# Down projection of a hybrid encoder layer: four weight sums per feature tile made on GpSimd instead of VectorE

## The chip, the cores and the metric

The kernel runs on one core of one Trainium2 chip. Its time is the device time of one execution in microseconds; the kernel before took 1054.2 us (median of 3 runs, 1054.15 to 1054.25). The core has five instruction queues that run side by side and meet only at semaphores: TensorE (PE, with its weight loads shown apart as PEld), VectorE (DVE), ScalarE (ACT), GpSimd (POOL) and SyncE (SP), which here only issues DMAs.

## The reference, cut to what matters

One layer: a mixer (attention beside an mLSTM), then a convolutional feed-forward block, all in float32, for 1024 tokens of width 1024.

```
u = causal_dwconv(rmsnorm(x) @ w_up, w_conv, b_conv)      # width 2 * 2816
gate, up = split(u)
x = x + (silu(gate) * up) @ w_down                        # 2816 -> 1024
return rmsnorm(x, final_g)
```

The change lies in the last product, `act @ w_down`: (1024 x 2816) times (2816 x 1024).

## The kernel before, in words

Every float32 matrix product is made of three products of float32r parts: each operand is split into a rounded part `hi` (an ACT copy) and a rest `lo = x - hi` (a DVE subtraction of two SBUF tiles), and TensorE sums hi*hi, hi*lo and lo*hi.

The down product is, on top of that, a Strassen-Winograd scheme: `act` and `w_down` are cut into 2 x 2 blocks (A11 to A22 for the activation, B11 to B22 for the weights), and seven block products replace eight. Their order is `DOWN_ORDER = (1, 2, 6, 7, 5, 4, 3)`. Each block product sums over 11 feature tiles k of 128 features (`KT = 11`), so the stage is 77 steps; step n is product number n // 11 of that order and feature tile n % 11. One step (`down_high`, `down_low`, `down` in the code) is

- ACT: two `d_hi` copies 128x512, of the activation tile and of the weight tile (L1091);
- DVE: two `d_lo` subtractions 128x512 (L1667);
- PE: 12 matmuls, four token blocks times three parts (L2133 to L2136).

The split tiles lie in a ring of four steps (`RING = 4`), so ACT and DVE can be at most about three steps ahead of PE. A finished block product is added to the rows of x by four DVE additions from PSUM (`y_add`, L1745), which stand in the DVE queue behind steps 5 to 8 of the following product.

The scheme needs sums of blocks. Of the activation: S1 to S4; of the weights: T1 = B12 - B11, T2 = B22 - T1, T3 = T2 - B11, T4 = B21 - T2. Each is one 128x512 subtraction or addition of two SBUF tiles for each of the 11 feature tiles, 44 of the S kind and 44 of the T kind, all on DVE (`down_sum`, L1661). The table `SUMS` says beside which product they are made, and `SUM_AHEAD = 2` puts them into the DVE queue two steps before the step that uses them: T1 and T2 two steps ahead of product 2, S1 and S2 of product 6, T3 and S3 of product 7, T4 of product 4, S4 of product 3. Within a step the queue reads low, sum, low, sum, and behind it a `y_add` where there is one.

All loads stand in the one SP queue. For product 2 the tiles come through a ring of three (`STREAM_RING`, L545 and L546): the load of tile k waits until DVE has split tile k - 3. With each goes one pair of tiles of A21 and A22 (L537, L538). The tiles of B21 for k = 0 to 5 (L554) are loaded once product 2 is split, the other five while product 7 runs.

GpSimd runs masks, a few scalings of the attention and the mLSTM gate (L714, L720) and small DMAs; after 309.3 us of the span it has nothing left to do.

Of the kernel before, what the change touches and what calls it, by code (L numbers as in the profile page):

```python
# [5 lines left out]
ALU = mybir.AluOpType  # L6
# [8 lines left out]
NK = D // P  # L15
# [39 lines left out]
KT = FT // 2  # L55
# [26 lines left out]
    return 32 * times * A21_GROUP.count(A21_GROUP[k])  # L82


SUMS = {2: ("T1", "T2"), 6: ("S1", "S2"), 7: ("T3", "S3"), 4: ("T4",), 3: ("S4",)}
SUM_COUNT = {}
for _p in DOWN_ORDER:
    for _k in range(KT):
        for _name in SUMS.get(_p, ()):
            SUM_COUNT[(_name, _k)] = len(SUM_COUNT) + 1  # L90
SUM_AHEAD = 2
SQUARED = ((0, 0), (1, 1), (1, 0), (0, 1))

# [65 lines left out]
def hymba_kernel(nc, x, norm1_g, w_in, b_in, w_qk_conv, b_qk_conv, attn_sinks, g_att_out, g_ml_out,  # L159
# [13 lines left out]
    with ExitStack() as ctx:  # L173
# [149 lines left out]
        def column(name, n, k=1):  # L323
# [6 lines left out]
        bank = [pz[0][:, 0:HALF], pz[0][:, HALF:], pz[1][:, 0:HALF], pz[1][:, HALF:]] + [p[:, :] for p in pd]  # L330


        names = """table_loaded gain_loaded gain_turned gain_ready vec_loaded vec_turned vec_ready
            small_loaded gate_w_loaded const_made mem_made
            x_squared x_rooted x_rstd x_scaled x_turned h_hi_made h_lo_made
            gate_w_cleared gate_w_spread z_hi_made z_split z_done z_evac
# [11 lines left out]
            t_step t_hi_made t_lo_made wa_hi_made wa_made sum_step ws_hi_made ws_made product_done  # L348
            u11_copied u11_added u21_copied u21_added u22_copied u22_added u12_copied
            conv_first conv_tap silu_made act_made  # L350
            down_summed down_hi_made down_split down_used down_done y_added x1_loaded final_g_loaded
            x2_squared x2_mean x2_rooted x2_rstd y_made y_stored""".split()
        s = {n: sem(n) for n in names}
        tile_loaded = [sem(f"tile_loaded{i}") for i in range(NT)]
# [271 lines left out]
        def _(pool):  # L626
# [90 lines left out]
            for i in range(NT):  # L717
# [2 lines left out]
                nc.gpsimd.tensor_tensor(z[:, MV:MV + 4, i * P:(i + 1) * P], ml_t[:, i % 2, :, :],  # L720
                                        ml_gate[:, i % 2, :, :], ALU.mult).then_inc(s["ml_kept"], 1)


        @block.scalar
        def _(act):
# [35 lines left out]
            def z_keep(b):  # L761

                act.wait_ge(s["z_done"], b + 1)
                src = pz[b % 2]
                if b == 0:
                    act.wait_ge(s["const_made"], 8)
                    act.wait_ge(s["small_loaded"], 48)
                    nc.scalar.activation(row_a[0:ML_HEADS, :], src[0:ML_HEADS, :], ACT.Identity,
                                         bias=gate_b[0:ML_HEADS, :]).then_inc(s["gi_ready"], 1)
                    nc.scalar.activation(row_b[32:36, :], src[32:36, :], ACT.Identity,  # L770
                                         bias=gate_b[32:36, :]).then_inc(s["z_evac"], 1)
                    return
# [294 lines left out]
            def down_high(n):  # L1067
# [8 lines left out]
                if p in (3, 4, 5, 6, 7):  # L1076
                    act.wait_ge(s["down_summed"], SUM_COUNT[({6: "S2", 7: "S3", 5: "S2", 4: "T4", 3: "S4"}[p], k)])
# [95 lines left out]
        def _(dve):  # L1173
# [42 lines left out]

            def vectors():

                dve.wait_ge(s["vec_turned"], 3)
                nc.vector.tensor_copy(vec[:, NK:VEC_A], bank[4][:, NK:VEC_A])  # L1220
                nc.vector.tensor_copy(vec[:, VEC_A:VEC_A + VEC_B], bank[5][:, 0:VEC_B])
                nc.vector.tensor_copy(vec[:, VEC_A + VEC_B:VECS], bank[6][:, 0:VEC_C]).then_inc(s["vec_ready"], 1)
# [404 lines left out]
                    .then_inc(s["act_made"], 1)  # L1627

            def down_sum(name, k):
                if name == "T1":  # L1630
                    g = B12_GROUP[k]
                    dve.wait_ge(b12_loaded[g], (16 if g < 2 else 0) + 32 * B12_GROUP.count(g))
                    args = (b12[k], b12[k], b11[k], ALU.subtract)
                elif name == "T2":
                    dve.wait_ge(s["down_summed"], SUM_COUNT[("T1", k)])
                    args = (b22[k], b22[k], b12[k], ALU.subtract)
                elif name == "S1":
                    dve.wait_ge(a21_loaded[A21_GROUP[k]], a21_total(k, 1))
                    args = (a21[k], a21[k], a22[k], ALU.add)
                elif name == "S2":  # L1640
                    dve.wait_ge(s["down_summed"], SUM_COUNT[("S1", k)])
                    args = (a11[k], a21[k], a11[k], ALU.subtract)
                elif name == "S3":
                    dve.wait_ge(s["down_summed"], SUM_COUNT[("S2", k)])
                    if k >= 2:
                        dve.wait_ge(s["down_split"], 2 * down_step(7, k - 2) + 1)
                    args = (s3[k % 2], a22[k], a11[k], ALU.subtract)
                elif name == "T3":
                    args = (b11[k], b22[k], b11[k], ALU.subtract)
                else:  # L1650
                    if name == "S4":
                        dve.wait_ge(a21_loaded[A21_GROUP[k]], a21_total(k, 2))
                    elif k < 6:
                        u = k % STREAM_RING
                        dve.wait_ge(stream_loaded[u], 32 * len(range(u, KT, STREAM_RING)) + 32)
                    else:
                        dve.wait_ge(tile_loaded[0], 16 + 32 + 16 * (KT - 6))
                    args = (a21[k], a21[k], a11[k], ALU.subtract) if name == "S4" else \
                        (b21[k], b21[k], b22[k], ALU.subtract)
# [118 lines left out]
        def _(pe):  # L1778
# [402 lines left out]
```

## Time and profile before

| | |
|---|---|
| median of 3 runs | 1054.2 us |
| the profiled execution, its own time | 1054.37 us |
| its span, from the first to the last instruction | 1052.6 us |
| PE / DVE / ACT / POOL busy | 1024.2 / 728.0 / 500.2 / 74.4 us |
| granted TensorE clock, mean of the span | 0.994 |

The up projection gives way to the down stage at about 834 us of the span; PE's last matmul ends at about 1046 us. A row of the trace names the engine, the line of the kernel, the operation, the tile written and the tiles read. Tile names leave out numbers: `d_hi` and `d_lo` are the split parts, `a`, `a_raw` and `s` activation tiles, `b` and `b_raw` weight tiles. "PE busy" counts matmuls from start to modelled end, and they overlap; whether PE really runs without holes is better read from the number of matmuls in a stretch.

### The profile page before, as it was taken

What the parts mean: (1) busy time and instruction counts of PE and PEld (TensorE: products, weight loads), DVE (VectorE), ACT (ScalarE), POOL (GpSimd) and SP (SyncE); (2) the same over time, 40 slices, a digit from 0 to 9 for tenths busy, and PEclk for the clock granted to TensorE, in tenths of its full rate; (3) what the DMA queues carried; (4) which work ended last, traced back from release to release, by engine and by line L of the source; (5) the groups of instructions that cost most, each with busy time, mean ns of one, the idle gap of its engine ahead of it and who ended that gap; (6) DMA issues with size and microseconds to landing.
All of it is one profiled execution on the core that took longest, in us unless ns stands there. A gap on an engine that the chain in (4) does not pass through costs nothing.

```text
span 1052.6 us, 13256 instructions
## 1 busy us (share of the span) xinstructions
PE 1024.2 (97%) x4933; PEld 845.9 (80%) x4933; DVE 728.0 (69%) x1153; ACT 500.2 (48%) x939; POOL 74.4 (7%) x80
## 2 busy tenths in 40 slices
PE   5999999999989999799999999999999999999997
PEld 4888888888778888688888888888888887888886
DVE  5352555641675567898778777777787778996796
ACT  7632445443653324465445445454454634444564
POOL 5020222220330000000000000000000000000000
PEclk9999999999999999899999999999999999999999
DMA  7126111110242224233223122231230998125104
GB/s 223 43 73 149 40 31 30 40 41 21 62 140 81 80 80 140 60 101 115 66 81 100 60 94 88 80 100 60 81 101 21 362 391 306 59 86 186 58 1 161
DMA packets 108640, 107.75 MB, mean 102 GB/s; under 512 B 13330, under 2 KB 81032, under 8 KB 108576
## 3 DMA queue, kind: packets, MB, share of 16 engines
q1 hardware_dynamic: 107040, 103.56, 31.1%
q0 software_dynamic: 1536, 3.34, 1.3%
q8 instruction: 39, 0.64, 0.3%
q14 instruction: 25, 0.20, 0.1%
HBM read 86.93 MB, written 19.96 MB: 102 GB/s over the span
## 4 chain that ended last, share of the span: by engine, by line
PE 91%; DVE 4%; ACT 2%; DMA 2%; issue 1%; SPq 0%; DVEq 0%; POOL 0%; ACTq 0%; POOLq 0%
PE pz L1815 19%; PE pz L2112 7%; PE pz L2113 7%; PE pz L2114 7%; PE pd L2112 6%; PE pd L2114 6%; PE pd L2113 6%; PE pd L2136 4%; PE pd L2133 4%; PE pd L2135 4%; PE pd L2043 3%; PE pd L2041 3%; PE pd L2042 3%; PE pz L2133 3%; PE pz L2136 3%; PE pz L2135 3%
## 5 line engine op out<-in xcount | busy, mean ns | idle before, releaser
L1016 ACT ACTIVATE ws_hi<-raw 128x512 fp32r<-128x512 f32 x88 | 52.9, 626 | 107.8 <-PE pz L2114 52.1
L1815 PE MATMUL pz<-h_hi,w_hi 128*128 128x512 f32 x304 | 99.2, 399 | 2.6 <-DVE h_lo L1203 2.6
L2112 PE MATMUL pz<-ht_hi,ws_hi 128*128 128x512 f32 x240 | 94.7, 395 | 5.3 <-DVE u L1597 5.3
L1815 PE MATMUL pz<-h_lo,w_hi 128*128 128x512 f32 x304 | 96.8, 391 | 0.0
L1815 PE MATMUL pz<-h_hi,w_lo 128*128 128x512 f32 x304 | 96.3, 390 | 0.0
L2113 PE MATMUL pz<-ht_lo,ws_hi 128*128 128x512 f32 x240 | 94.5, 394 | 0.0
L2114 PE MATMUL pz<-ht_hi,ws_lo 128*128 128x512 f32 x240 | 94.3, 393 | 0.0
L2112 PE MATMUL pd<-ht_hi,ws_hi 128*128 128x512 f32 x200 | 77.8, 389 | 0.0
L2113 PE MATMUL pd<-ht_lo,ws_hi 128*128 128x512 f32 x200 | 77.8, 389 | 0.0
L2114 PE MATMUL pd<-ht_hi,ws_lo 128*128 128x512 f32 x200 | 77.8, 389 | 0.0
L1620 DVE SCALAR_TENSOR_TENSOR gate<-u,vec,gate 128x1023 f32<-128x1023 f32 (+1 forms) x44 | 56.5, 1284 | 20.0 <-ACT gate L1058 19.2
L1815 PEld LDWEIGHTS pz<-h_hi,w_hi 128*128 128x128 f32 x304 | 55.4, 188 | 14.6 <-DVE h_lo L1203 2.4
L1815 PEld LDWEIGHTS pz<-h_hi,w_lo 128*128 128x128 f32 x304 | 57.1, 188 | 12.5
L1815 PEld LDWEIGHTS pz<-h_lo,w_hi 128*128 128x128 f32 x304 | 57.1, 188 | 11.7
L1590 DVE TENSOR_TENSOR ws_lo<-raw,ws_hi 128x512 fp32r<-128x512 f32 x88 | 58.6, 687 | 0.9 <-ACT ws_hi L1016 0.9
L2112 PEld LDWEIGHTS pz<-ht_hi,ws_hi 128*128 128x128 f32 x240 | 45.7, 191 | 15.4 <-DVE ws_lo L1590 5.7
L1620 DVE SCALAR_TENSOR_TENSOR lift<-u,vec,lift 128x1023 f32<-128x1023 f32 (+1 forms) x44 | 56.2, 1278 | 0.1
L1209 DVE TENSOR_TENSOR w_lo<-raw,w_hi 128x1024 fp32r<-128x1024 f32 x19 | 23.2, 1222 | 45.3 <-ACT w_hi L756 45.3
L756 ACT ACTIVATE w_hi<-raw 128x1024 fp32r<-128x1024 f32 x19 | 20.1, 1057 | 71.5 <-PE pz L1815 70.3
L2114 PEld LDWEIGHTS pz<-ht_hi,ws_lo 128*128 128x128 f32 x240 | 45.8, 191 | 9.7
L2113 PEld LDWEIGHTS pz<-ht_lo,ws_hi 128*128 128x128 f32 x240 | 45.8, 191 | 9.5
L1091 ACT ACTIVATE d_hi<-a 128x512 fp32r<-128x512 f32 x44 | 27.8, 631 | 53.8 <-PE pd L2136 25.0
(297 smaller groups left out, 2495.7 us busy)
## 6 DMA issues: line engine op xcount, KB each, us to landing
raw<-in_w_up SPq DMA_DIRECT2D x48, 512.0 KB, 4.8
b<-in_w_down SPq DMA_DIRECT2D x49, 256.0 KB, 7.2
act_rows<-gate SPq DMA_DIRECT2D x22, 512.0 KB, 2.7
a<-act_rows SPq DMA_DIRECT2D x44, 256.0 KB, 5.4
raw<-in_w_in SPq DMA_DIRECT2D x14, 512.0 KB, 3.7
x_in<-in_x SPq DMA_DIRECT2D x8, 512.0 KB, 6.0
x_again<-in_x SPq DMA_DIRECT2D x8, 512.0 KB, 4.1
b_raw<-in_w_down SPq DMA_DIRECT2D x14, 256.0 KB, 6.3
```

What stands on the lines that cost most here:

```text
L1016: nc.scalar.activation(ws_hi[m][:, :, :], summand(p, i), ACT.Copy).then_inc(s["ws_hi_made"], 1)
L1590: nc.vector.tensor_tensor(ws_lo[m][:, :, :], summand(p, i), ws_hi[m][:, :, :].bitcast(F32), ALU.subtract)\
L1620: nc.vector.scalar_tensor_tensor(out=dst[:, back:], in0=src[:, 0:S - back], scalar=w, in1=dst[:, back:], op0=ALU.mult, op1=ALU.add).then_i ...
L1815: ins = mm(dst[:, h * HALF:(h + 1) * HALF], w[:, c], v[:, h * HALF:(h + 1) * HALF], start=first, stop=last)
L2041: mm(bank[4 + n % 4], mix_hi[u][:, k, :], wo_hi[:, k, c], start=k == 0, stop=False)
L2042: mm(bank[4 + n % 4], mix_hi[u][:, k, :], wo_lo[:, k, c], start=False, stop=False)
L2112: mm(dst, wh[:, k, :], xh[:, k, :], start=begins and k == 0, stop=False, skip_group_check=not begins)
L2113: mm(dst, wh[:, k, :], xl[:, k, :], start=False, stop=False, skip_group_check=not begins)
L2114: ins = mm(dst, wl[:, k, :], xh[:, k, :], start=False, stop=k == KH - 1, skip_group_check=not begins)
L2133: mm(dst, d_hi[m, 0][:, c], d_hi[m, 1][:, :], start=begins and k == 0, stop=False, skip_group_check=not begins)
L2135: mm(dst, d_hi[m, 0][:, c], d_lo[m, 1][:, :], start=False, stop=False, skip_group_check=not begins)
L2136: ins = mm(dst, d_lo[m, 0][:, c], d_hi[m, 1][:, :], start=False, stop=k == KT - 1, skip_group_check=not begins)
```

## The change

The T sums leave the DVE queue and are put at the end of the GpSimd queue, in the order T1(0), T2(0), T1(1), T2(1), ..., T2(10), then T3(0) to T3(10), then T4(0) to T4(10). Each is the same operation on the same tiles. They are counted in a semaphore of their own (`weights_summed`), and the `d_hi` copies that read such a tile wait for it. Two pairs of semaphores at the start of the kernel are merged to make room for it; the waits there ask for the same events as before.

```
-SUMS = {2: ("T1", "T2"), 6: ("S1", "S2"), 7: ("T3", "S3"), 4: ("T4",), 3: ("S4",)}
+SUMS = {6: ("S1", "S2"), 7: ("S3",), 3: ("S4",)}
...
+            def weight_sum(name, k):
+                if name == "T1":
+                    g = B12_GROUP[k]
+                    pool.wait_ge(tile_loaded[A11_GROUP[k]], 16 + 32 * A11_GROUP.count(A11_GROUP[k]))
+                    pool.wait_ge(b12_loaded[g], (16 if g < 2 else 0) + 32 * B12_GROUP.count(g))
+                    dst, x, y = b12[k], b12[k], b11[k]
+                elif name == "T2":
+                    pool.wait_ge(s["weights_summed"], WEIGHT_SUM_COUNT[("T1", k)])
+                    dst, x, y = b22[k], b22[k], b12[k]
+                elif name == "T3":
+                    pool.wait_ge(s["down_split"], 2 * down_step(1, k) + 2)
+                    pool.wait_ge(s["weights_summed"], WEIGHT_SUM_COUNT[("T2", k)])
+                    dst, x, y = b11[k], b22[k], b11[k]
+                else:
+                    if k < 6:
+                        u = k % STREAM_RING
+                        pool.wait_ge(stream_loaded[u], 32 * len(range(u, KT, STREAM_RING)) + 32)
+                    else:
+                        pool.wait_ge(tile_loaded[0], 16 + 32 + 16 * (KT - 6))
+                    dst, x, y = b21[k], b21[k], b22[k]
+                nc.gpsimd.tensor_tensor(dst[:, :], x[:, :], y[:, :], ALU.subtract).then_inc(s["weights_summed"], 1)
+
+            for k in range(KT):
+                weight_sum("T1", k)
+                weight_sum("T2", k)
+            for k in range(KT):
+                weight_sum("T3", k)
+            for k in range(KT):
+                weight_sum("T4", k)
...
+                if p in (4, 5, 6, 7):
+                    act.wait_ge(s["weights_summed"],
+                                WEIGHT_SUM_COUNT[({6: "T2", 7: "T3", 5: "T1", 4: "T4"}[p], k)])
```

The DVE queue before, at steps 14 and 15 (tiles 3 and 4 of product 2; `b_5_136`, `b_5_147` are the tiles of T1(5) and T2(5)):

```order
L1667 TENSOR_TENSOR d_lo_0_192<-a_raw_175,d_hi_0_191 128x512
L1661 TENSOR_TENSOR b_5_136<-b_5_136,b_5_125 128x512
L1667 TENSOR_TENSOR d_lo_1_194<-b_raw_178,d_hi_1_193 128x512
L1661 TENSOR_TENSOR b_5_147<-b_5_147,b_5_136 128x512
L1667 TENSOR_TENSOR d_lo_0_196<-a_raw_176,d_hi_0_195 128x512
L1661 TENSOR_TENSOR b_6_137<-b_6_137,b_6_126 128x512
L1667 TENSOR_TENSOR d_lo_1_198<-b_raw_179,d_hi_1_197 128x512
L1661 TENSOR_TENSOR b_6_148<-b_6_148,b_6_137 128x512
```

The same two steps and the next one in the DVE queue now, with the `y_add` behind step 16:

```order
L1691 TENSOR_TENSOR d_lo_0_192<-a_raw_175,d_hi_0_191 128x512
L1691 TENSOR_TENSOR d_lo_1_194<-b_raw_178,d_hi_1_193 128x512
L1691 TENSOR_TENSOR d_lo_0_196<-a_raw_176,d_hi_0_195 128x512
L1691 TENSOR_TENSOR d_lo_1_198<-b_raw_179,d_hi_1_197 128x512
L1691 TENSOR_TENSOR d_lo_0_184<-a_raw_177,d_hi_0_183 128x512
L1691 TENSOR_TENSOR d_lo_1_186<-b_raw_180,d_hi_1_185 128x512
L1769 TENSOR_TENSOR x_whole_243<-x_whole_243,pd 128x512
```

The four sums between the splits are gone; a step of product 2 is two DVE operations instead of four.

The GpSimd queue now, at the change from T2 to T3 and from T3 to T4, with what each waits for (before, the queue ended with L720's eight operations):

```order
L748 TENSOR_TENSOR b_10_141<-b_10_141,b_10_130 128x512 [waits b12_loaded2,tile_loaded5]
L748 TENSOR_TENSOR b_10_152<-b_10_152,b_10_141 128x512 [waits weights_summed]
L748 TENSOR_TENSOR b_0_120<-b_0_142,b_0_120 128x512 [waits weights_summed,down_split]
L748 TENSOR_TENSOR b_1_121<-b_1_143,b_1_121 128x512 [waits weights_summed,down_split]
...
L748 TENSOR_TENSOR b_10_130<-b_10_152,b_10_130 128x512 [waits weights_summed,down_split]
L748 TENSOR_TENSOR a_raw_175<-a_raw_175,b_0_142 128x512 [waits stream_loaded0]
L748 TENSOR_TENSOR a_raw_176<-a_raw_176,b_1_143 128x512 [waits stream_loaded1]
```

T3 asks only for splits of product 1 and for T2, which are long past by then, so the 33 sums T1 to T3 follow each other as fast as GpSimd makes them; T4(0) to T4(5) follow as soon as B21's tiles have landed.

## Rows read from the trace of the kernel before

**Rows 1.** Page, part 1: busy us of each engine, share of the span, instructions.
```profile
PE 1024.2 (97%) x4933; PEld 845.9 (80%) x4933; DVE 728.0 (69%) x1153; ACT 500.2 (48%) x939; POOL 74.4 (7%) x80
```
**Rows 2.** Busy time by stretch: length, PE, PEld, DVE, ACT, POOL, clock, DMA share, GB/s.
```profile
860.00:890.00 30.00, 28.69 (x124) 22.49 (x123) 22.41 (x38) 9.23 (x16) 0.00 (x0) 1.00 1.03 373
890.00:920.00 30.00, 30.00 (x133) 24.55 (x132) 30.00 (x51) 13.85 (x24) 0.00 (x0) 1.00 0.17 56
950.00:980.00 30.00, 30.00 (x135) 24.82 (x134) 17.97 (x29) 12.69 (x22) 0.00 (x0) 1.00 0.60 192
```
**Rows 3.** Waits from 871 to 893 us: us in total, times, longest.
```profile
ACT d_hi L1091 <- DMA b_raw<-in_w_down: 19.4, 8, 8.3
PEld pz L2133 <- DVE d_lo L1667: 3.3, 5, 1.7
PE pz L2133 <- DVE d_lo L1667: 1.3, 1, 1.3
```
**Rows 4.** Chain that ended last, 870 to 897 us: start us, us, what.
```profile
871.65 0.69 DVE d_lo L1667
872.34 0.60 DVE b L1661
872.94 0.61 DVE d_lo L1667
...
873.60 0.50 PE pz L2133
...
882.08 0.40 PE pz L2133
...
882.95 0.23 PE pz L2133
...
891.03 0.47 PE pz L2133
```
**Rows 5.** Timeline of ACT, 863 to 878 us: start, us, instruction, [idle before].
```profile
870.98 0.63 ACT L1091 ACTIVATE d_hi<-a_raw 128x512 fp32r<-128x512 f32 x1 [8.32 <-DMA b_raw<-in_w_down]
...
873.69 0.63 ACT L1091 ACTIVATE d_hi<-a_raw 128x512 fp32r<-128x512 f32 x1 [1.56 <-DMA b_raw<-in_w_down]
...
876.36 0.63 ACT L1091 ACTIVATE d_hi<-a_raw 128x512 fp32r<-128x512 f32 x1 [1.52 <-DMA b_raw<-in_w_down]
```
**Rows 6.** Groups of DVE, 800 to 1053 us, the sums of weight tiles.
```profile
L1661 DVE TENSOR_TENSOR b<-b,b 128x512 f32<-128x512 f32 x38 | 26.4, 693 | 0.0
```
**Rows 7.** Timeline of POOL: the same kind of operation in earlier stages.
```profile
194.95 1.99 POOL L714 TENSOR_TENSOR probs<-probs,inv 128x512 f32<-128x512 f32 x1 [5.62 <-DVE inv L1332]
...
273.69 1.28 POOL L720 TENSOR_TENSOR z<-ml_t,ml_gate 128x512 f32<-128x512 f32 x1 [38.72 <-DVE ml_t L1447]
```
**Rows 8.** DVE beside those two, and the line L1279: ns min/median/max.
```profile
194.78 1.25 DVE L1271 SCALAR_TENSOR_TENSOR qk_acc<-z,vec,qk_acc 128x1022 f32<-128x1022 f32 x1
195.95 2.06 DVE L1279 SCALAR_TENSOR_TENSOR q_inter<-q_inter,z 128x1024 f32<-128x1024 f32 x1
...
274.69 1.35 DVE L1352 SCALAR_TENSOR_TENSOR wo_lo<-raw,vec,wo_hi 128x1024 fp32r<-128x1024 f32 x1 [1.09 <-ACT wo_hi L851]
...
L1279 DVE SCALAR_TENSOR_TENSOR q_inter<-q_inter,z x2: 2062/2064/2067, 181.6 to 196.0; 128x1024 f32<-128x1024 f32 x2
```
**Rows 9.** Timeline of DVE, 878 to 883 us: a y_add and what follows.
```profile
879.44 0.68 DVE L1745 TENSOR_TENSOR x_whole<-x_whole,pd 128x512 f32<-128x512 f32 x1
880.04 0.69 DVE L1667 TENSOR_TENSOR d_lo<-a_raw,d_hi 128x512 fp32r<-128x512 f32 x1
```
**Rows 10.** Lines L531 and L554: issue ns, first and last start us; us to landing.
```profile
L531 SPq DMA_DIRECT2D b<-in_w_down x11: 430/555/1416, 827.4 to 840.7; - x11
...
DMA to landing us min/median/max: 8.0/9.2/10.2
...
L554 SPq DMA_DIRECT2D b_raw<-in_w_down x3: 430/430/431, 894.7 to 895.7; - x3
...
DMA to landing us min/median/max: 2.6/3.7/6.3
```

More of the change, by code:

```diff
@@ L90 @@
             SUM_COUNT[(_name, _k)] = len(SUM_COUNT) + 1
+WEIGHT_SUM_COUNT = {}
+for _names in (("T1", "T2"), ("T3",), ("T4",)):
+    for _k in range(KT):
+        for _name in _names:
+            WEIGHT_SUM_COUNT[(_name, _k)] = len(WEIGHT_SUM_COUNT) + 1
 SUM_AHEAD = 2
@@ L330, in hymba_kernel @@
         bank = [pz[0][:, 0:HALF], pz[0][:, HALF:], pz[1][:, 0:HALF], pz[1][:, HALF:]] + [p[:, :] for p in pd]
-        names = """table_loaded gain_loaded gain_turned gain_ready vec_loaded vec_turned vec_ready
+        names = """table_loaded gain_loaded vec_loaded vec_turned vec_ready
             small_loaded gate_w_loaded const_made mem_made
@@ L350, in hymba_kernel @@
             conv_first conv_tap silu_made act_made
-            down_summed down_hi_made down_split down_used down_done y_added x1_loaded final_g_loaded
+            down_summed weights_summed down_hi_made down_split down_used down_done y_added x1_loaded final_g_loaded
             x2_squared x2_mean x2_rooted x2_rstd y_made y_stored""".split()
@@ L743, in h_high @@
                 if n == 0:
-                    act.wait_ge(s["gain_ready"], 1)
+                    act.wait_ge(s["vec_ready"], 1)
                 act.wait_ge(s["x_turned"], n + 1)
@@ L773, in z_keep @@
                 j = b - 1
-                act.wait_ge(s["vec_ready"], 1)
+                act.wait_ge(s["vec_ready"], 2)
                 if j == MO:
@@ L1075, in down_high @@
                     act.wait_ge(a21_loaded[A21_GROUP[k]], a21_total(k, 2))
-                if p in (3, 4, 5, 6, 7):
-                    act.wait_ge(s["down_summed"], SUM_COUNT[({6: "S2", 7: "S3", 5: "S2", 4: "T4", 3: "S4"}[p], k)])
+                if p in (3, 5, 6, 7):
+                    act.wait_ge(s["down_summed"], SUM_COUNT[({6: "S2", 7: "S3", 5: "S2", 3: "S4"}[p], k)])
+                if p == 4:
+                    act.wait_ge(a21_loaded[A21_GROUP[k]], a21_total(k, 1))
+                if p in (4, 5, 6, 7):
+                    act.wait_ge(s["weights_summed"],
+                                WEIGHT_SUM_COUNT[({6: "T2", 7: "T3", 5: "T1", 4: "T4"}[p], k)])
                 if n == 1:
@@ L1180, in after @@
                 dve.wait_ge(s["dve_step"], steps[0])
-            dve.wait_ge(s["gain_turned"], 1)
-            nc.vector.tensor_copy(vec[:, 0:NK], bank[7][:, 0:NK]).then_inc(s["gain_ready"], 1)
+            dve.wait_ge(s["vec_turned"], 1)
+            nc.vector.tensor_copy(vec[:, 0:NK], bank[7][:, 0:NK]).then_inc(s["vec_ready"], 1)
             def spread_gates():
@@ L1217, in vectors @@
             def vectors():
-                dve.wait_ge(s["vec_turned"], 3)
+                dve.wait_ge(s["vec_turned"], 4)
                 nc.vector.tensor_copy(vec[:, NK:VEC_A], bank[4][:, NK:VEC_A])
@@ L1629, in down_sum @@
             def down_sum(name, k):
[L1630 to L1637, printed above, removed]
+                if name == "S1":
                     dve.wait_ge(a21_loaded[A21_GROUP[k]], a21_total(k, 1))
@@ L1647, in down_sum @@
                     args = (s3[k % 2], a22[k], a11[k], ALU.subtract)
-                elif name == "T3":
-                    args = (b11[k], b22[k], b11[k], ALU.subtract)
-                else:
[L1651 to L1659, printed above, removed]
+                else:
+                    dve.wait_ge(a21_loaded[A21_GROUP[k]], a21_total(k, 2))
+                    args = (a21[k], a21[k], a11[k], ALU.subtract)
                 dst, x, y, op = args
@@ L1783, in _ @@
             pe.wait_ge(s["gain_loaded"], 16)
-            nc.tensor.transpose(bank[7][:, 0:NK], vec_rows[0:NK, 0, :], ident[0:NK, 0:NK]).then_inc(s["gain_turned"], 1)
+            nc.tensor.transpose(bank[7][:, 0:NK], vec_rows[0:NK, 0, :], ident[0:NK, 0:NK]).then_inc(s["vec_turned"], 1)
             def turn_x(i, features):
@@ L1789, in turn_x @@
                     if i == 0 and k == NK - 1:
-                        pe.wait_ge(s["gain_ready"], 1)
+                        pe.wait_ge(s["vec_ready"], 1)
                     if i == NT // 2 and k >= 6:
```

## The prediction

> **What bounds the kernel now.** I read the page first: PE is busy for 97% of the span, DVE for 69%, POOL for 7% [rows 1]. So a change off PE can only matter where PE has holes, or where it makes new ones. The table by stretch shows where: in the down stage PE starts 133 to 135 matmuls in 30 us wherever it is fed, that is 30 / 133 x 12 = 2.71 us for a step of 12; only from 860 to 890 us are there 124, nine or ten fewer, about 2.1 us of hole [rows 2]. From 890 to 920 us DVE is busy for all of 30 us, and yet PE has no hole: DVE just keeps up there. From 950 us on DVE has 12 us in 30 to spare, and PE is still full.
>
> The waits say what the hole is: PE and its weight loads wait for DVE's lows, five times, and ACT waits 19.4 us for the stream's tiles [rows 3]. The chain shows one hole at step 14, where the tile lands at 870.98 and PE starts at 873.60, with a weight sum of 0.60 us between the two lows; and then four steps whose first matmul takes 0.40 to 0.47 us instead of 0.23 [rows 4], about 0.9 us together. Those four have a y_add behind them: four DVE operations and a y_add at 0.60 us each, by the starts 879.44 and 880.04 [rows 9], are 3.0 us against 2.71. Tiles meanwhile arrive every 2.67 to 2.71 us [rows 5], with the DMA engines full [rows 2]: that pace stays, whatever DVE does.
>
> **What the sums cost now and then.** Removed are 44 DVE operations of 0.69 us that follow each other at 0.60 [rows 4, 6]. Most are hidden: those of T3 and T4 stand where PE never waits. What they leave if GpSimd were free of side effects: the 0.60 of step 14 and the 0.9 of the four steps, together -1.5 us. The rest of step 14's hole is the late tile and stays.
>
> Added are 44 operations on GpSimd. One such operation of 128x512 takes 1.28 us where DVE stands still as it begins [rows 7]. Beside DVE the trace shows more: at 194.95 POOL's operation took 1.99 us, waiting behind DVE's L1271; and the next DVE operation, L1279, took 2.06 us where its neighbour of the same kind and length took 1.25 [rows 7, 8]. Both instances of L1279 did (2062 and 2067 ns). Both L1271 and L1279 read two SBUF tiles, and so do the lows and the S sums of the down stage. So I read: the two engines take turns, each for a whole turn, and one POOL turn stops DVE by 2.06 - 1.25 = 0.81 us, while the sum it replaces took DVE 0.60. The bounds of that price: almost nothing (at 274.69 DVE's L1352 came late into POOL's operation and took 1.35, 0.10 more than L1271's 1.25 [rows 8]) and the whole 1.28. I take 0.81, the row where DVE's next operation stood waiting, since in this stage one nearly always does.
>
> The Trainium skill, page "SBUF — State Buffer", section "SBUF: two separate sides", says that GpSimd and a DVE operation with two SBUF inputs hold the shared pair of ports as an exclusive lock for the whole instruction. The turns of the trace agree with it; the length does not quite, 0.81 of 1.28 us, and the measurement decides; with the whole instruction the sum would be that of the rival "whole instruction" below.
>
> **Where the turns fall.** B12's tiles are issued from 827.4 to 840.7 us and land about 9.2 us later [rows 10]: T1(0) can begin near 837, the next four pairs near 842, the rest near 850. From 842 on GpSimd has 31 sums up to T3(10), at 1.28 us with DVE idle and 0.60 + 0.81 = 1.41 beside it: 40 to 44 us, so T1 and T2 end near 870 and T3 near 882 to 886.
>
> - Up to step 13 the ring is full: ACT waits for PE, three steps ahead, and with 2 us for the copies and lows some 6 us are left, so a low that is 0.81 late hides in that. The first two sums meet the convolution's last taps and the last gate product, at most 2 x 0.81 later; behind that product stands SP's last store and all loads of product 2, but the DMA engines have 8 to 10 us of transfers queued there [rows 10], so the order and the pace of the landings hold. I put both at nothing; without that cover it would be up to 1.6 us.
> - Step 14: the low behind the landing finds POOL part way through a turn, half of 0.81 on average, and the second low behind a full turn of 0.81 instead of a sum of 0.60: 0.40 + 0.21 = +0.6 (bounds: -0.6 without turns, +1.0 with two full ones).
> - Steps 15 to 19, while T3 runs: two lows and two turns, 2 x 1.41 = 2.82 us against PE's 2.71, +0.11 for about five steps, +0.5, in place of the 0.9 above: -0.4. The y_adds read one operand from PSUM; I let them run beside POOL's turn. If they wait too, up to 1 us more.
> - Product 6, the dear place. Here DVE needs 4 x 0.60 = 2.40 of each 2.71 us, 0.31 to spare. Product 2's last tile arrives at about 870.98 + 7 x 2.68 = 889.7, its lows end 0.65 + 3 x 0.60 later, at 892.2; PE gets to that step at 873.6 + 0.6 + 0.5 + 7 x 2.71 = 893.7: DVE leads by 1.5 us. B21's tiles are issued around 893.4 to 895.7 and land 3.7 us later [rows 10], at 897 to 899; lead by then 1.5 + 2 x 0.31 = 2.1. Now T4(0) to T4(5) run, six turns of 0.81, 4.9 us, in 6 x 1.41 = 8.5 us or 3.1 steps, which give 1.0 of spare: 2.1 + 1.0 - 4.9 = -1.8, so PE waits about 2.0 us. The four y_add steps right behind are 3.0 against 2.71, 4 x 0.29 = 1.2; before, the lead paid that, now only some 0.4 has grown back: +0.8.
> - Product 7 loses T3 on DVE (1.80 a step), the lead returns. T4(6) to T4(10) come after 949.4 + 3.7, in product 5, where DVE is idle 40% of the time [rows 2]: nothing. As waits: T3 is wanted some 8 us before PE's step 33, 893.7 + 12 x 2.71 - 8 = 918, and is done by 886; T4 before step 55, at 978, and is done by 960: ACT should not wait for GpSimd.
>
> Sum: +0.6 - 0.4 + 2.0 + 0.8 = +3.0 us. PE runs without holes behind it, so nothing takes it back. The profiled execution took 1054.4, 0.2 above the median of the runs; from the median, 1057.2 us.
>
> **Rivals.**
> - *No turns that matter* (not slower): GpSimd gets the ports only when DVE pauses, or a plain subtraction doesn't contend. For it: no row has a plain TENSOR_TENSOR of DVE beside POOL, only its three-operand form. Against it: between L1271 and L1279 DVE did not pause, and POOL got in. It gives the -1.5 alone: 1052.7. It decides from there that DVE's lows stay at 0.69 us beside POOL.
> - *Turns, but paid from the lead:* each costs DVE 0.5 net, because starts overlap (0.69 long, 0.60 apart), T4 then costs 6 x 0.5 = 3.0 against 3.1 of lead, and what is left is +0.6 - 0.4 and the 0.8: 1055.2.
> - *The whole instruction* blocks (1.28): step 14 +1.3; T3 at 2 x 1.88 = 3.76 a step, 1.05 too much for six steps, +6.3, less the 0.9; T4 6 x 1.28 - 3.1 = +4.6; y_adds +0.8: together +12, 1066.
> - *The late tile comes earlier:* product 2's first splits end 0.6 us sooner, the ring's loads go out sooner, and the rest of step 14's hole (1.3 - 0.6) shrinks too: -2.2, 1052.0. Against it: the DMA engines are full, and the landing stands behind loads that were issued before.
>
> **How the numbers follow.** About 0.2%, 2.1 us, is what can be told from no change. Forecast 0.55 (its own range 1055.5 to 1061.5; 0.50 of it slower, 0.05 within); no turns 0.13 (0.10 within, 0.03 faster); paid from the lead 0.18 (0.12 within, 0.06 slower); whole instruction 0.11 (slower); earlier tile 0.03 (faster). Together faster 0.06, same 0.27, slower 0.67. The range runs from the no-turns case at 1052.7 to 1063.5, part of the way to the dearest.
>
> **What would show it.** Right: POOL operations of 1.3 to 1.9 us from 842 to 886 and around 897 to 907; lows and S sums beside them of about 1.4 to 1.5 us instead of 0.69, normal elsewhere; no stretched first matmuls in steps 17 to 20; a PE hole of some 2 us between 898 and 908, where there was none, with DVE named as the releaser. Wrong: lows at 0.69 us beside POOL; or ACT waiting for a weight sum of GpSimd; or holes that lie in product 2 instead of product 6.

## The result, and the profile after

The changed kernel is slower: 1068.97 us as the median of five runs (1066.52 to 1071.53) against 1054.2 us (1052.36 to 1054.42) for the kernel before, a ratio of 1.0147 with a 95% interval of 1.0136 to 1.0158. That is 14.8 us. The forecast was 1057.2 us with a range up to 1063.5: the sign was right, the size was not, and the range was missed. The profiled execution is the slowest of the five (1071.53 us), so the counts below add up to some 17 us and not to 14.8.

The profile of that execution (span 1069.8 us) gives the engines and the group of the new line, in the same columns as [rows 1] and [rows 6]:

```profile
PE 1029.8 (96%) x4933; PEld 846.5 (79%) x4933; DVE 746.7 (70%) x1109; ACT 500.4 (47%) x939; POOL 157.2 (15%) x124
...
L748 POOL TENSOR_TENSOR b<-b,b 128x512 f32<-128x512 f32 x38 | 63.8, 1705 | 568.2 <-DMA b<-in_w_down 567.4
```

DVE has 44 instructions fewer and is busy for 18.7 us more than in [rows 1]: what stays on DVE became slower. And a sum on GpSimd takes 1705 ns, not the 1.28 us of [rows 7].

By stretch, columns as in [rows 2], each stretch 10 us long:

```profile
845.00:855.00 10.00, 5.80 (x24) 4.35 (x24) 10.00 (x6) 2.30 (x4) 9.84 (x6) 1.00 1.01 351
...
875.00:885.00 10.00, 8.86 (x37) 6.34 (x36) 10.00 (x7) 3.33 (x6) 9.92 (x7) 1.00 0.87 298
...
925.00:935.00 10.00, 7.36 (x22) 5.53 (x21) 10.00 (x14) 3.46 (x6) 3.56 (x3) 0.71 0.00 0
```

Two columns tell it. In PE's count, 44 to 46 matmuls in 10 us means that PE is fed; here are 24, then 36 or 37 in each of the four stretches up to 895 us, and then again a hole at 925 us. In DVE's count, six or seven instructions in 10 us without a pause are 1.4 to 1.7 us each, where the kernel before had up to 18. Over 845 to 945 us PE starts 369 matmuls, in the kernel before 448; 79 matmuls at 2.71 / 12 = 0.226 us are 17.8 us, against the 17.2 us by which the spans differ. So the whole loss lies in these 100 us: 50 matmuls up to 905 us, beside T1 to T3, and 29 behind it, beside T4(0) to T4(5).

DVE's timeline shows how (start, us, what; in brackets the idle time before and who ended it), first in the kernel before, then in the changed one, at the same place:

```profile
836.20 2.60 DVE L1620 SCALAR_TENSOR_TENSOR gate<-u,vec,gate 128x1023 f32<-128x1023 f32 x2 [1.33 <-ACT gate L1058]
...
841.84 0.69 DVE L1667 TENSOR_TENSOR d_lo<-b,d_hi 128x512 fp32r<-128x512 f32 x1
...
844.17 0.69 DVE L1667 TENSOR_TENSOR d_lo<-b,d_hi 128x512 fp32r<-128x512 f32 x1
```

```profile
836.11 3.52 DVE L1660 SCALAR_TENSOR_TENSOR gate<-u,vec,gate 128x1023 f32<-128x1023 f32 x2 [1.33 <-ACT gate L1093]
...
844.82 1.75 DVE L1691 TENSOR_TENSOR d_lo<-b,d_hi 128x512 fp32r<-128x512 f32 x1
846.49 2.31 DVE L1666 TENSOR_TENSOR gate<-gate,lift 128x1024 f32<-128x1024 f32 x1
...
850.41 1.75 DVE L1691 TENSOR_TENSOR d_lo<-b,d_hi 128x512 fp32r<-128x512 f32 x1
852.09 1.77 DVE L1691 TENSOR_TENSOR d_lo<-a,d_hi 128x512 fp32r<-128x512 f32 x1
853.78 1.78 DVE L1691 TENSOR_TENSOR d_lo<-b,d_hi 128x512 fp32r<-128x512 f32 x1
```

A low now takes 1.75 to 1.78 us, and the starts 850.41, 852.09 and 853.78 lie 1.69 us apart (1.70 on the mean of the 23 spacings from 848.72 to 887.78) instead of 0.60: one turn of GpSimd costs DVE 1.10 us. The taps and the gate product meet turns as well (3.52 against 2.60, 2.31 against 1.22), and the delays add up: the lows of step 4 end at 846.57 instead of 842.53, those of step 5 at 852.16 instead of 844.86. PE's timeline at the first matmuls of steps 4 and 5 in the kernel before:

```profile
844.92 0.39 PE L2133 MATMUL pd<-d_hi,d_hi 128*128 128x512 f32 x1
...
847.64 0.39 PE L2133 MATMUL pd<-d_hi,d_hi 128*128 128x512 f32 x1
```

And in the changed one at those of steps 4, 5 and 6, with the three holes that come of it; below it a piece of the chain of waits behind them:

```profile
846.62 0.50 PE L2157 MATMUL pd<-d_hi,d_hi 128*128 128x512 f32 x1 [1.63 <-DVE d_lo L1691]
...
852.22 0.50 PE L2157 MATMUL pd<-d_hi,d_hi 128*128 128x512 f32 x1 [2.57 <-DVE d_lo L1691]
...
855.61 0.50 PE L2157 MATMUL pd<-d_hi,d_hi 128*128 128x512 f32 x1 [0.38 <-DVE d_lo L1691]
```

```profile
848.80 36.40 DVE d_lo L1691 x22
```

The chain runs through 22 lows in a row; at 1.70 us from start to start two of them are 3.4 us, for a step that takes PE 2.71. So DVE is the bound from step 5 on, not only near step 14. On GpSimd's side the sums follow each other all the while, 52.93 / 31 = 1.71 us each:

```profile
842.88 52.93 POOL L748 TENSOR_TENSOR b<-b,b 128x512 f32<-128x512 f32 x31 [2.09 <-DMA b<-in_w_down]
```

T4 is a second story. The timelines of GpSimd, then of DVE at the y_add in question:

```profile
909.64 13.84 POOL L748 TENSOR_TENSOR a_raw<-a_raw,b 128x512 f32<-128x512 f32 x3 [13.83 <-DMA b_raw<-in_w_down]
923.45 5.11 POOL L748 TENSOR_TENSOR b_raw<-b_raw,b 128x512 f32<-128x512 f32 x3
```

```profile
918.25 0.68 DVE L1685 TENSOR_TENSOR a<-a,a 128x512 f32<-128x512 f32 x1
918.85 0.68 DVE L1769 TENSOR_TENSOR x_whole<-x_whole,pz 128x512 f32<-128x512 f32 x1
919.45 1.19 DVE L1691 TENSOR_TENSOR d_lo<-a,d_hi 128x512 fp32r<-128x512 f32 x1
920.56 1.77 DVE L1685 TENSOR_TENSOR a<-a,a 128x512 f32<-128x512 f32 x1
```

GpSimd's three operations from 909.64 take 13.84 us; the first alone takes 10.45 us (1735, 1736 and 10447 ns are the least, the middle and the most of the three). Till 918.85 DVE runs on undisturbed at 0.60 us apart. Then comes the y_add at 918.85, which reads one operand from PSUM, and from there the two alternate. The six turns so fell into the steps with a y_add, the dearest ones.

### The profile page after: what moved, and what is told of

Same layout as the page of the kernel before. It is cut to its first block, busy times and chain, and to the rows that moved or that the text cites. A ratio compares the mean times of both kernels' runs of the same rounds, so it can differ in the third digit from the quotient of the medians.

```text
span 1069.8 us, 13278 instructions
## 1 busy us (share of the span) xinstructions
PE 1029.8 (96%) x4933; PEld 846.5 (79%) x4933; DVE 746.7 (70%) x1109; ACT 500.4 (47%) x939; POOL 157.2 (15%) x124
## 4 chain that ended last, share of the span: by engine, by line
PE 84%; DVE 12%; ACT 2%; issue 1%; DMA 1%; DVEq 0%; SPq 0%; POOL 0%; ACTq 0%; POOLq 0%
PE pz L1839 19%; PE pz L2136 7%; PE pz L2137 7%; PE pz L2138 7%; PE pd L2137 6%; PE pd L2138 6%; PE pd L2136 6%; DVE d_lo L1691 5%; PE pd L2067 3%; PE pd L2065 3%; PE pd L2066 3%; PE pd L2157 2%; PE pd L2159 2%; PE pd L2160 2%; PE pz L2157 2%; PE pz L2160 2%
## 5 line engine op out<-in xcount | busy, mean ns | idle before, releaser
L748 POOL TENSOR_TENSOR b<-b,b 128x512 f32<-128x512 f32 x38 | 63.8, 1705 | 568.2 <-DMA b<-in_w_down 567.4
L2157 PE MATMUL pd<-d_hi,d_hi 128*128 128x512 f32 x132 | 53.6, 406 | 8.9 <-DVE d_lo L1691 8.9
L1691 DVE TENSOR_TENSOR d_lo<-a,d_hi 128x512 fp32r<-128x512 f32 x44 | 41.1, 934 | 21.8 <-ACT d_hi L1131 21.7
L2157 PE MATMUL pz<-d_hi,d_hi 128*128 128x512 f32 x132 | 52.3, 396 | 3.1 <-DVE d_lo L1691 3.1
```

The lines of the kernel that those rows point to most:

```text
L748: nc.gpsimd.tensor_tensor(dst[:, :], x[:, :], y[:, :], ALU.subtract).then_inc(s["weights_summed"], 1)
L1691: nc.vector.tensor_tensor(d_lo[m, u][:, :], down_source(p, k)[u][:, :], d_hi[m, u][:, :].bitcast(F32), ALU.subtract).then_inc(s["down_spli ...
L2157: mm(dst, d_hi[m, 0][:, c], d_hi[m, 1][:, :], start=begins and k == 0, stop=False, skip_group_check=not begins)
```

## The experiments

The main theory from here on: while GpSimd reads SBUF and DVE runs operations with two SBUF operands, they take turns, and a turn costs DVE 1.10 us; PE loses what a step's DVE work then exceeds 2.71 us by, once the lead is used up. Rivals were a price for each sum wherever it stands, contention by GpSimd's writes, and a loss from the order of the queue (the sums' place) and not from the engine.

**T1 to T3 alone, T4 alone.** The two halves of the change, the other sums back on DVE.

```
 e1:  +SUMS = {6: ("S1", "S2"), 7: ("S3",), 4: ("T4",), 3: ("S4",)}
 e2:  +SUMS = {2: ("T1", "T2"), 6: ("S1", "S2"), 7: ("T3", "S3"), 3: ("S4",)}
```

> T1, T2 and T3 on GpSimd, T4 on VectorE as before. Turns theory (each GpSimd sum beside VectorE's two-SBUF operations makes one of them last 1.70 us from start to start instead of 0.60): all of the holes between 845 and 905 us stay, in which TensorE starts some 50 matmuls fewer than before, 50 x 0.2265 = 11 us, and the hole and the halved clock around 920 to 935 us go: 1064 to 1066. If the loss were mainly T4's (its hole and the clock behind it): below 1060. If the loss comes from ScalarE waiting for sums that GpSimd makes too late: same as the changed kernel minus nothing, 1068 to 1070.

> T4 alone on GpSimd. Turns theory: T4(0) stands until the first y_add of product 6 lets it in, near 908 us, then six turns of 1.10 us each against a lead of about 2 us plus four y_add steps: 3 to 6 us with the lower clock, 1057 to 1060; T4(6) to T4(10) cost nothing. If T4 only hurt because T1 to T3 had used up the lead: 1054 to 1055.

T1 to T3 alone took 1063.08 us, ratio 1.0104 (1.0088 to 1.0119) to 1053.09 us for the kernel before on that chip: +10.0 us, a little under the 1064 to 1066 us expected. T4 alone took 1058.82 us, ratio 1.0061 (1.0045 to 1.0076): +5.7 us. Together 15.7, and the whole change measured 14.8: the two parts add, and both are dear. In the run with T1 to T3 one stretch reads like the changed kernel's (columns as above), and with T4 alone DVE's timeline shows the same entry at a y_add:

```profile
875.00:885.00 10.00, 8.87 (x37) 6.37 (x36) 10.00 (x7) 2.31 (x4) 10.00 (x7) 1.00 0.91 298
```

```profile
908.11 0.68 DVE L1772 TENSOR_TENSOR x_whole<-x_whole,pz 128x512 f32<-128x512 f32 x1
908.70 1.19 DVE L1694 TENSOR_TENSOR d_lo<-a,d_hi 128x512 fp32r<-128x512 f32 x1
909.82 1.77 DVE L1688 TENSOR_TENSOR a<-a,a 128x512 f32<-128x512 f32 x1
```

GpSimd had been released at 899.20 there, and DVE did not slow down before 908.70. Two kernels, the same operation that opens the door.

**GpSimd only writes.** Instead of its 44 differences GpSimd fills the same tiles with a constant, at the same places and with the same waits, so the weight sums are left out.

```
-nc.gpsimd.tensor_tensor(dst[:, :], x[:, :], y[:, :], ALU.subtract).then_inc(s["weights_summed"], 1)
+nc.gpsimd.memset(dst[:, :], 0.0).then_inc(s["weights_summed"], 1)
```

> The 44 weight sums on GpSimd are replaced by memsets of the same tiles in the same places with the same semaphores (the weights are zero in the sums, the output is not the reference's); a memset reads nothing. Turns theory, with the contention in reading: lows stay at 0.69 us, and what is left is the gain of taking the sums from VectorE, -1.5 us: 1052.7. If the loss lies in waits, semaphores or the order of queues: 1064 or more, as the changed kernel. If writes take turns too, in between, 1056 to 1062.

It took 1051.78 us, ratio 0.999 (0.9981 to 0.9999): the whole loss is gone. All 64 lows from 848 to 935 us lie between 0.676 and 0.694 us (least, median, most of one of their five groups, in ns):

```profile
L1691 DVE TENSOR_TENSOR d_lo<-b,d_hi x21: 676/683/686, 848.1 to 934.2; 128x512 fp32r<-128x512 f32 x21
```

So neither the writes nor the place of the sums, nor the waits for them, cost anything; what is left is the reading. (A memset is also shorter, 0.52 us; a copy, next, takes 0.61 by itself and does cost DVE turns, so the length is not the reason.) The 1.3 us gained, with an interval of 0.1 to 2.0, agree with what the forecast had as -1.5 for a GpSimd free of side effects.

**GpSimd reads one tile.** A copy of one tile in place of each difference (again without the weight sums).

```
-nc.gpsimd.tensor_tensor(dst[:, :], x[:, :], y[:, :], ALU.subtract).then_inc(s["weights_summed"], 1)
+nc.gpsimd.tensor_copy(dst[:, :], (y if name in ("T1", "T2", "T4") else x)[:, :]).then_inc(s["weights_summed"], 1)
```

> GpSimd makes a plain copy of one weight tile in place of each of the 44 differences (so the weight sums are left out of the product); places, waits and writes stay. Theory, the two engines take turns wherever GpSimd reads SBUF while DVE reads two SBUF tiles: DVE's lows stay near 1.7 us apart and the time near that of the changed kernel, 1064 to 1070 us. Rival, only an operation with two SBUF operands on both engines contends: lows at 0.60 us apart, 1051 to 1053.5 us, like the run that only writes. In between (a copy that holds the ports for less): 1055 to 1062 us, with lows between 0.6 and 1.7 us apart.

1052.36 us, ratio 0.9998 (0.9989 to 1.0007): no change to the kernel before. But the lows were not at 0.60:

```profile
848.35 1.09 DVE L1691 TENSOR_TENSOR d_lo<-b,d_hi 128x512 fp32r<-128x512 f32 x1
849.37 1.09 DVE L1691 TENSOR_TENSOR d_lo<-a,d_hi 128x512 fp32r<-128x512 f32 x1
```

They start 1.02 us apart: a copy takes turns too, at 0.42 us each. The expectation tied this pace to 1055 to 1062 us, and that was wrong in a way that teaches: 2 x 1.02 = 2.04 us fits into a step of 2.71, so the same mechanism at 0.4 of the price costs nothing.

**The pair by itself.** All sums on DVE, and behind the stored output six stretches of 24 DVE differences of 128x512 beside 8 operations of GpSimd.

```
+SEGS = (("two", "dve"), ("gap", "dve"), ("two", "pool"), ("copy", "pool"), ("memset", "pool"), ("psum", "pool"))
...
+  for m in range(24):
+      y = bank[0] if kind == "psum" or kind == "gap" and m == 11 else tb[:, :]
+      nc.vector.tensor_tensor(td[m][:, :], ta[:, :], y, ALU.subtract).then_inc(s["mt_dve"], 1)
```

> All weight sums on DVE, and behind the stored output six extra stretches that measure the pair by itself: 24 differences of two SBUF tiles, 128x512, back to back on DVE beside 8 operations of GpSimd. The total time is longer by those stretches and says nothing. Stretch 1, DVE already runs back to back when GpSimd's difference is released: if order decides, DVE stays at 0.60 us apart and GpSimd's first operation stands until DVE's 24 are through, about 18 x 0.60 = 10.8 us; if the engines always take turns, DVE slows to 1.70 us after one operation. Stretch 2, the same with one operation of DVE that reads PSUM as the 12th: GpSimd gets in right there, and from then 1.70. Stretch 3, GpSimd first: 1.70 from the start, 8 turns of 1.10 us each. Stretch 4, GpSimd copies one tile: 0.60 if one operand doesn't contend, 1.1 to 1.7 if it does. Stretch 5, GpSimd memset: 0.60. Stretch 6, DVE reads one operand from PSUM: DVE stays near 0.60, GpSimd near 1.28.

Timeline of GpSimd, then of DVE, one row for each stretch (the second has three on DVE):

```profile
1056.05 20.35 POOL L749 TENSOR_TENSOR m_pool<-m_in,m_in 128x512 f32<-128x512 f32 x8 [3.88 <-DVE m_dve L1819]
1080.28 15.66 POOL L749 TENSOR_TENSOR m_pool<-m_in,m_in 128x512 f32<-128x512 f32 x8 [3.88 <-DVE m_dve L1819]
1099.04 12.49 POOL L749 TENSOR_TENSOR m_pool<-m_in,m_in 128x512 f32<-128x512 f32 x8 [3.10 <-DVE m_dve L1819]
1122.45 7.25 POOL L745 COPY m_pool<-m_in 128x512 f32<-128x512 f32 x8 [10.93 <-DVE m_dve L1819]
1140.60 3.79 POOL L747 MEMSET m_pool<- 128x512 f32 x8 [10.90 <-DVE m_dve L1819]
1155.94 9.85 POOL L749 TENSOR_TENSOR m_pool<-m_in,m_in 128x512 f32<-128x512 f32 x8 [11.56 <-DVE m_dve L1819]
```

```profile
1052.20 14.54 DVE L1819 TENSOR_TENSOR m_dve<-m_in,m_in 128x512 f32<-128x512 f32 x24 [4.12 <-POOL m_in L734]
1076.43 6.71 DVE L1819 TENSOR_TENSOR m_dve<-m_in,m_in 128x512 f32<-128x512 f32 x11 [9.69 <-POOL m_pool L749]
1083.06 0.68 DVE L1819 TENSOR_TENSOR m_dve<-m_in,pz 128x512 f32<-128x512 f32 x1
1083.66 15.23 DVE L1819 TENSOR_TENSOR m_dve<-m_in,m_in 128x512 f32<-128x512 f32 x12
1100.43 21.87 DVE L1819 TENSOR_TENSOR m_dve<-m_in,m_in 128x512 f32<-128x512 f32 x24 [1.54 <-POOL m_pool L749]
1123.19 17.29 DVE L1819 TENSOR_TENSOR m_dve<-m_in,m_in 128x512 f32<-128x512 f32 x24 [0.89 <-POOL m_pool L745]
1141.26 14.54 DVE L1819 TENSOR_TENSOR m_dve<-m_in,m_in 128x512 f32<-128x512 f32 x24 [0.78 <-POOL m_pool L747]
1157.33 14.44 DVE L1819 TENSOR_TENSOR m_dve<-m_in,pz 128x512 f32<-128x512 f32 x24 [1.54 <-POOL m_pool L749]
```

Stretch 1: DVE, already running, needs 14.54 us for its 24, as beside a memset; GpSimd's first operation took 11.81 us and got through when DVE was done. Stretch 2: one operation from PSUM lets GpSimd in, and the 12 behind it take 15.23 us where 12 alone take some 7.3. Stretch 3: GpSimd first, and DVE takes 21.87 us, 7.33 more for the seven operations that still lie beside it, 1.05 us each. Stretch 4: copies, 17.29, 2.75 / 7 = 0.39 us each. Stretches 5 and 6, a memset, or DVE with one operand from PSUM: nothing. Every row came as the turns have it, and order decides who waits.

**One sum for each step.** T1 alone on GpSimd, each sum released by the lows of its step; T2 to T4 on DVE.

```
+            for k in range(KT):
+                pool.wait_ge(s["down_split"], 2 * (4 + k) + 2)
+                weight_sum("T1", k)
```

> Eleven sums (T1) on GpSimd, at most one for each step of the product: the sum of T1(k) starts behind the lows of step 4+k, where DVE is about to pause; T2, T3 and T4 on DVE, T1 no longer. Theory, a turn costs 1.10 us of DVE and only what exceeds the spare of a step counts: 1.20 + 0.60 + 1.10 = 2.9 us of DVE in a step of 2.71 for six steps at the most, paid from the lead, and the steps with a y_add have 0.60 less: no loss, perhaps the 0.9 us gained, 1051.5 to 1054 us on the chip that gave 1053.1 for the kernel before. Rival, each sum on GpSimd has its price wherever it stands (10.0 us for 31 sums is 0.32 us a sum): 11 x 0.32 = +3.5 us, 1055.5 to 1058 us, with PE holes behind the lows of steps 5 to 14.

1052.63 us, ratio 0.9997 (0.9988 to 1.0005): no loss, though the turns are there. DVE's timeline, and the same stretch by count:

```profile
852.30 1.78 DVE L1675 TENSOR_TENSOR b<-b,b 128x512 f32<-128x512 f32 x1
854.00 0.68 DVE L1681 TENSOR_TENSOR d_lo<-b,d_hi 128x512 fp32r<-128x512 f32 x1
854.60 0.68 DVE L1681 TENSOR_TENSOR d_lo<-a,d_hi 128x512 fp32r<-128x512 f32 x1
855.20 1.78 DVE L1675 TENSOR_TENSOR b<-b,b 128x512 f32<-128x512 f32 x1
```

```profile
855.00:865.00 10.00, 10.00 (x46) 8.28 (x45) 10.00 (x11) 3.44 (x6) 6.31 (x4) 1.00 1.05 387
```

GpSimd gets in at once here, between two lows that follow each other 0.61 us apart (its row, then DVE's; the low before began at 849.39); so it was, each time behind an operation without a pause after it, with the first nine of the eleven sums:

```profile
849.55 1.67 POOL L734 TENSOR_TENSOR b<-b,b 128x512 f32<-128x512 f32 x1 [0.63 <-DVE d_lo L1681]
...
850.00 1.78 DVE L1681 TENSOR_TENSOR d_lo<-b,d_hi 128x512 fp32r<-128x512 f32 x1
```

One operation in three bears a turn, a step is 855.20 - 852.30 = 2.90 us of DVE, and PE still starts 46 matmuls: 0.19 us too much for a few steps is paid from the lead. So there is no fixed price for a sum: eleven at T1 to T3's rate of 10.0 us for 33 would have been +3.3. (The expectation divided by 31; the rows have 2 + 31.) The 0.9 us hoped for did not show.

**T4 later.** T4 alone on GpSimd, released at the end of product 7.

```
+            pool.wait_ge(s["down_split"], 2 * down_step(7, KT - 2) + 2)
             for k in range(KT):
                 weight_sum("T4", k)
```

> T4 alone on GpSimd, as in the run that gave 1058.8 us, but all eleven sums begin behind the lows of product 7's tenth step, so that they fall into the end of product 7 and product 5, where DVE has some 40% to spare. Theory, the 5.7 us that T4 cost were six turns in product 6, where DVE has 0.31 us to spare in a step: they go, 1052 to 1054 us. Rival, a sum on GpSimd has its price wherever it stands (5.7 us for T4): 1057 to 1060 us. Or the sums come too late and ACT waits for them: above 1055 us with a wait of ACT for GpSimd before step 55.

1052.89 us, ratio 0.9999 (0.999 to 1.0009). The same eleven sums that cost 5.7 us cost nothing here, though two lows of a step take 3.4 us beside them; PE starts as many matmuls as ever in the stretch with all eleven:

```profile
935.00:965.00 30.00, 30.00 (x134) 24.82 (x134) 28.62 (x32) 12.78 (x23) 19.60 (x11) 1.00 0.56 180
```

**All sums on GpSimd, T1 to T3 behind step 5.**

```
+            pool.wait_ge(s["down_split"], 2 * 5 + 2)
             for k in range(KT):
                 weight_sum("T1", k)
```

> All 44 sums on GpSimd as in the changed kernel, but T1 to T3 begin only behind the lows of step 5 (near 845 us), so that the taps, the last gate product and the lows of steps 4 and 5 meet no turn. Theory, each step loses what its lows exceed 2.71 us by once the lead is used up: the 4.6 us that PE lost before steps 5 and 6 (1.63 + 2.57 + 0.38) go, the lead of some 2.5 us is used up by steps 6 to 9 at 0.69 each, and from there each step loses 0.69 as before, now up to step 21 instead of 18: about 3 us less than the changed kernel's 1069 us, 1064.5 to 1067.5 us. Rival, only the count of turns matters: no change, 1068 to 1070.5 us. Rival, the convolution's end is where it is lost and the steps behind it are hidden: 1057 to 1061 us.

1067.05 us, ratio 1.013 (1.0113 to 1.0147). The time lies where the account by steps has it, but the interval overlaps that of the changed kernel (1.0136 to 1.0158), so by time alone this run doesn't decide. The stretches are clearer:

```profile
845.00:855.00 10.00, 10.00 (x46) 8.29 (x45) 10.00 (x7) 4.02 (x8) 9.77 (x7) 1.00 1.05 395
...
865.00:875.00 10.00, 7.99 (x34) 5.93 (x33) 8.29 (x7) 2.42 (x5) 9.77 (x7) 1.00 1.00 366
```

The hole of 845 to 855 us is gone, and PE is full for 20 us beside DVE at 1.70 us a low: that is the lead being eaten. Then the loss is as before. From 845 to 945 us PE starts 381 matmuls instead of 369: 12 x 0.226 = 2.7 us, near the 3 expected. That is less than the 4.6 us of the holes ahead of steps 4 to 6: what was saved there was in part lost again further on, with 31 and 23 matmuls from 885 to 905 us against 37 and 43 in the changed kernel.

**Everything on DVE, T1 and T2 earlier.** The other way to clear step 14 of its sums.

```
+                for k in range(KT):
+                    if min(7 + k, 13) == n:
+                        down_sum("T1", k)
+                        down_sum("T2", k)
```

> All sums on VectorE, but T1 and T2 two steps earlier: T1(0), T2(0) behind the lows of step 7, one pair a step up to step 12, and the last five pairs behind step 13, where VectorE stands still for 7 us before. It tests the size of the gain I gave to the removal (-0.6 at step 14, -0.9 at the four y_add steps): 1052.7. If those holes are set by the late tile and the DMA pace alone: 1054.2. If the five pairs run into the landing of step 14's tile: 1055.

1051.93 us, ratio 0.9985 (0.9976 to 0.9994): 1.2 us gained without GpSimd.

**And the residual rows later.** The same, with two of the three loads of rows of x behind product 2's tiles in the SP queue.

```
...
+            load_whole(0, 0)
             for k in range(STREAM_RING, KT):
                 load_stream(k)
                 load_a21(k)
+            load_whole(1, 0)
+            load_whole(1, 1)
```

> All sums on DVE, T1 and T2 some steps earlier, and two of the three loads of residual rows that stand ahead of the stream moved behind it, so that product 2's tiles arrive earlier. If what is left of the hole of step 14 is the late tile: another 1 us gained beside the run with T1 and T2 earlier (1051.9 us), 1050 to 1051.5 us. Rival, the tiles arrive at the pace of the full DMA engines, or product 2's next loads wait on something else: no change to that run, 1051.5 to 1052.5 us. If a y_add then waits for its rows, DVE stands and the time rises above 1053 us.

1050.4 us, ratio 0.9974 (0.9966 to 0.9983), the fastest of all. The stretch of step 14, first in the run before this one, then here:

```profile
865.00:875.00 10.00, 9.10 (x41) 7.16 (x40) 6.45 (x10) 2.30 (x4) 0.00 (x0) 1.00 1.05 386
```

```profile
865.00:875.00 10.00, 10.00 (x46) 8.29 (x45) 8.48 (x15) 3.27 (x6) 0.00 (x0) 1.00 0.77 263
```

The five missing matmuls are back: the tile was late because of the rows that stood ahead of it, not because of DVE.

## Why the prediction was wrong, point by point

- *The mechanism* was right: turns between GpSimd's reads and DVE's operations with two SBUF operands, the y_adds exempt. The run that only writes, the copies and the six stretches show it.
- *The price of a turn* is the first step that failed: "one POOL turn stops DVE by 2.06 - 1.25 = 0.81 us". It is 1.10 (1.70 - 0.60 by the starts; the lengths, 1.77 - 0.69 = 1.08, say nearly the same). The 0.81 came from a single meeting at which GpSimd was part way through: its operation ended at 194.95 + 1.99 = 196.94, so at the 1.28 us of [rows 7] it had begun near 195.66, some 0.29 us ahead of L1279 at 195.95. That is an estimate from those rows, but 0.81 and 0.29 make 1.10. The error is small, what it did is not: a step has 2.71 - 1.20 = 1.51 us for two turns, 0.755 each. At 0.81 a step is 0.11 us over, at 1.10 it is 0.69 over, six times as much. The rival "the whole instruction", 1.28 and 1066 us, was the nearest to the result, and had a chance of 0.11. The forecast's own sign of being wrong came as well: 50 of the 79 lost matmuls lie ahead of product 6.
- *"Up to step 13 the ring is full ... some 6 us are left, so a low that is 0.81 late hides in that"* is the second. The slack was read from a later step and given to all. At steps 4 and 5 DVE comes straight from the convolution: in the kernel before the lows end at 842.53 and 844.86, and PE begins those steps at 844.92 and 847.64, so 2.4 and 2.8 us. And delays add: by step 5 some seven turns had made it 7.3 us. PE lost 1.63 + 2.57 + 0.38 = 4.6 us there, forecast nothing. The run behind step 5 got only some 2 to 3 us of it back, so the larger part of the loss up to T3's end, 50 matmuls or 11.3 us in all, goes by the price. From then on lead cannot hide a pace: 3.4 us a step against 2.71 up to the end of T3, where the forecast had an excess of 0.11 for five steps.
- *T1 to T3 done by 882 to 886 us:* they ended at 895.8, since each sum takes 1.70 beside DVE, not 1.41.
- *T4 in product 6*, forecast +2.0 and +0.8: alone it cost 5.7. The place was right. Two things were missed: the price, and that GpSimd would stand for 9.2 us (10.45 less the 1.28 of [rows 7]), so that the turns fell into the y_add steps, which have no spare at all. In the run with T4 alone the six turns cost DVE 5.4 us by the starts, not 4.9: four of some 1.10, and two of 0.5 that stand right behind a y_add (908.70 to 909.82 is 1.12 us). The lead was 2.4 us (the lows of the last step ahead of them end at 907.59, PE begins it at 909.96), and the 1.0 and 0.4 us that the forecast had DVE gain on top were not there: 5.4 + 1.2 for the y_adds - 2.4 = 4.2 us, against 20 matmuls fewer than before from 845 to 945 us in that trace, 4.5 us. In the profiled run of the whole change PE stood there for want of lows, and the granted clock was lower behind it: 1.00 up to 929 us, while PE started one matmul from 927 to 929, and 0.50, the 1.2 GHz level, from 930 to 936. From 929 to 936 PE started 22 matmuls where 7 / 0.226 = 31 fit, so about 2 of that execution's 17.2 us are the clock's, an estimate from those counts. The run with T4 alone kept 1.00 at its own hole, 915 to 925 us.
- *T4(6) to T4(10), nothing; ACT doesn't wait for GpSimd:* both right. PE is full from 950 to 980 us (134 matmuls), and no wait of ACT names GpSimd.
- *The gains, -1.5 us:* right as a term as far as the runs can tell, 1.3 (0.1 to 2.0) in the run that only writes and 1.2 (0.6 to 2.5) with all sums on DVE.
- *The hole at step 14:* in the changed kernel PE is so late that the late tile no longer shows (36 matmuls from 865 to 875 us as in the stretches around it), so +0.6 there never came up.

What stays open: what lets GpSimd in between back-to-back DVE operations. It got in at an operation with a PSUM operand, at a pause, and in the run behind step 5 at a low that began 0.15 us late (844.04 to 844.79). But it also got in with none of these: in the run with one sum for each step, between lows 0.61 us apart; in the changed kernel at 842.88, ahead of the low at 843.11, whose row overlaps the tap before it; and in the kernel before between L1271 and L1279, whose rows overlap [rows 8]. So a DVE queue without pauses does not by itself keep GpSimd out, and no run shows what made the difference.

## What to carry to other kernels

An operation moved to an idle engine is not free when the two engines take turns at reading, as GpSimd and DVE do here: price the turn by the pace of starts where both keep coming, not by a single meeting, and compare a whole step, turns included, with what the step has to spare, because near that threshold a third more in price was six times the excess of a step. Slack is read at the step that is charged, and delays in one queue add until it is used up. If the sums must go to GpSimd, one for each step or a stretch where DVE has time costs nothing; here, putting them earlier on DVE and the late tile's load ahead of loads that nobody waits for yet was worth more.

## What the runs showed of the hardware that was not expected

Which of the two engines is running can decide for long: a DVE queue that runs back to back kept a ready GpSimd operation waiting for 9.2 us in the changed kernel and 10.6 us in the first stretch by itself (11.81 less the 1.26 of one alone), at no cost to DVE, though in other places, named above, GpSimd got in between two such operations at once. Once it is in with its next operation ready, they alternate one to one and DVE pays 1.05 to 1.10 us for each, or 0.5 right behind an operation with a PSUM operand. The Trainium skill, page "SBUF — State Buffer", section "Who interferes with whom", says that a DVE instruction with two SBUF inputs contends with a GpSimd instruction that reads SBUF and not with one that only writes it, and that the order of issue decides who blocks. The first two agree with the runs here (1.70 us apart, 0.60 beside a memset), the third where GpSimd came first (stretch 3, and the sums one for each step); at T4(0) in the changed kernel fifteen DVE operations that began later went ahead of a GpSimd operation that was ready, and in stretch 1 seventeen, which the order of issue alone does not give. That the pair of ports they share is held for the whole instruction, as the section "SBUF: two separate sides" has it, comes near: 1.10 of 1.28 us by the pace.

In the two kinds tried the price is GpSimd's own length less 0.16 to 0.22 us: 1.26 us alone and 1.05 to 1.10 for a difference, 0.61 alone and 0.39 to 0.42 for a copy.
